# A mixture-of-experts loop on one core: order of the first projection's weight units in the 128-row blocks

## Chip, core and metric

The kernel runs on one core of a Trainium2 chip. The metric is the device time of one execution in microseconds; the median of three executions before the change was 1361.11 us (1359.87 to 1364.28).

## The reference

One layer of a hybrid decoder: 528 prompt and 8 sample tokens (536 in all) of width 1024 go through a mixer (a diagonal state-space model beside a short convolution), then through a mixture of experts, and a last norm. The mixer takes the first 260 us and is not touched. The experts, per token and for the four best of 32 experts:

```
gu = xe @ w_gate_up[e] + b_gate_up[e]          # 1024 -> 2048
gate, up = gu[:, :D_FF], gu[:, D_FF:]
gate = jnp.minimum(gate, SWIGLU_LIMIT)
up = jnp.clip(up, -SWIGLU_LIMIT, SWIGLU_LIMIT)
h = gate * jax.nn.sigmoid(SWIGLU_ALPHA * gate) * (up + 1.0)
return h @ w_down[e] + b_down[e]               # 1024 -> 1024
```

All is float32. An expert's weights are 8 MB of gate_up and 4 MB of down, and all 32 experts are used, so the loop moves all of them once.

## The kernel before

**Blocks.** After the router has ranked the experts by load, the loop handles 33 positions. A *wide* block takes up to 128 tokens of one expert, a *small* block 64, the last (*quarter*) block 32. The order is: one wide block (`wide_first` and the like), then 6 pairs of small and wide, one more small, a wide (the 15th position), then 8 pairs of wide and small, a last wide, and the quarter block, which has the weights of the last wide block. That is 17 wide blocks and 15 small ones.

**Weights.** An expert's weights come in 8 loads from the sync queue (SP, L1080): loads 0 to 3 bring gate_up, 2 MB each, rows 2j and 2j+1 of eight (k), for both halves of the gate and up columns, into `ring_lo`; loads 4 to 7 bring down, 1 MB each, into `w_out`. There is room for one expert: load j of the next expert overwrites load j of this one, so SP waits until this block has used it. Behind a wide block it waits for the semaphore `w_lo` (DVE has made the low part, so the raw weights are free); behind a small block for `s_used` (PE's matmuls), as small matmuls read `ring_lo` itself. `landed[j]` tells that load j is there.

**A wide block** is 24 *units*: 16 of gate_up (8 rows k, 2 halves of the hidden columns) and 8 of down. For each unit ACT makes `w_hi`, a rounded copy of the raw weights (`split`, L1958), DVE makes `w_lo`, the rest (`split`, L2314), and PE forms three products for each of two column blocks, x_hi w_hi + x_hi w_lo + x_lo w_hi (`products`, L2125), so 6 matmuls of 512 columns. Six slots hold `w_hi` and `w_lo`; ACT may run six units ahead of PE (`w_used`). `at(j, first)` gives the row and half of unit j. In all but the first block it goes half by half: units 0 to 7 are half 0 with k = 0 to 7, units 8 to 15 half 1. In the first block it goes row by row: both halves of k = 0, then of k = 1, and so on.

```
def at(j, first):
    return (j // 2, j % 2) if first else (j % KD, j // KD)
```

When all eight units of a half are done, ACT applies the gated activation (`gated`, L1977) and DVE the clip and product (`swiglu`, L2332 and L2335); PE transposes the hidden half (`h_transposes`, L2115), ACT and DVE make h_hi and h_lo (`take_h`, L1981 and L2327), and four units of down can run. All this is written out by hand as positions in each engine's list of units. Before: activation of half 0 after 8 units used, placed ahead of split 13 on ACT and DVE; transposes ahead of unit 12 on PE; take_h ahead of split 17. Half 1: after 16 units, ahead of split 20; transposes ahead of unit 18; take_h ahead of split 22. In the first block: activation of half 0 after 15 units, ahead of split 20, transposes ahead of unit 16.

**Loads behind a wide block** (`load_behind_wide`) wait for `w_lo` 10, 12, 14, ..., 24 within the block; behind the first block for 4, 8, 12, 16, 18, ..., 24.

**Between blocks.** In the small block ACT makes splits 0 and 1 of the next wide block, then x_hi of its tokens (`take_x`, L1963), and so on up to split 5; DVE follows with w_lo and x_lo (L2320). PE begins a wide block when x_lo is there. In a wide block DVE, ahead of split 11, makes the row numbers of the next block's tokens (`next_slots`), and GpSimd gathers them (L1883); PE transposes them ahead of unit 20, with the bias of the next block. A scatter with addition (L1891) stores each block's result.

Of the kernel before, what the change touches and what calls it, by code (L numbers as in the profile page):

```python
# [14 lines left out]
F32 = mybir.dt.float32  # L15
# [40 lines left out]
Q_TILES = TOK // Q_SLOTS + 1  # L56
UNITS = 24
LOADS = 8
SLOTS = 6
# [1673 lines left out]
def experts(nc, a, out, scratch, stack, sb, sem, bank, keep, mid, tb, landed):  # L1733
# [88 lines left out]
    def _(sp):  # L1822
# [9 lines left out]

        def load_behind_wide(e, q, lq, small=False, first=False):
# [10 lines left out]

        load_behind_wide(expert_at(sp, 1), 1, 0, True, first=True)
        with sp.Fori(0, EARLY - 1) as i:
# [101 lines left out]
    def _(act):  # L1948
        def split(q, lq, j, first=False):

            k, half = at(j, first)
# [6 lines left out]
            nc.scalar.activation(high(j), raw(j, first), ACT.Copy).then_inc(s["w_hi"], 1)  # L1958

# [33 lines left out]
        def wide(q, side, lq, next_parts):  # L1993
            for j in range(SLOTS, UNITS):
                if j == 13:
                    gated(q, lq, 0, 8)
                elif j == 17:
                    take_h(q, 0)
                elif j == 20:
                    gated(q, lq, 1, 16)  # L2000
                elif j == 22:
                    take_h(q, 1)
                split(q, lq, j)
            wide_end(q, side, lq, next_parts)

        def wide_first():

            for j in range(1, UNITS):
                if j == 20:
                    gated(0, 0, 0, 15)  # L2010
                elif j == 21:
                    gated(0, 0, 1, 16)
                elif j == 22:
                    take_h(0, 0)
                elif j == 23:
                    take_h(0, 1)
                split(0, 0, j, first=True)
            wide_end(0, 0, 0, 2)

        def wide_end(q, side, lq, next_parts):  # L2020
# [41 lines left out]
        act.sem_inc(s["y_free"], 1)  # L2062
        wide_first()
        with act.Fori(0, EARLY - 1) as i:
# [31 lines left out]
    def _(pe):  # L2096
# [20 lines left out]

        def products(lq, j, first_block=False):

            k, half = at(j, first_block)  # L2120
# [32 lines left out]

        def wide(q, lq, e_next, next_parts, first=False):
            pe.wait_ge(s["x_lo"], lq + 1)
            for j in range(UNITS):
                if j == 6:
                    select(e_next, q + 1)
                if j == (16 if first else 12):
                    h_transposes(q, 0)  # L2160
# [6 lines left out]
                if j == 20:  # L2167
# [6 lines left out]
                    else:  # L2174
                        set_bias_quarter(q + 1)
                products(lq, j, first)

# [89 lines left out]

        wide(0, 0, expert_at(pe, 1), 2, first=True)
        with pe.Fori(0, EARLY - 1) as i:
# [12 lines left out]
    def _(dve):  # L2282
# [27 lines left out]

        def split(lq, j, first=False):

            dve.wait_ge(s["w_hi"], UNITS * lq + (j + 1))
            v.tensor_tensor(low(j), raw(j, first), high(j).bitcast(F32), ALU.subtract).then_inc(s["w_lo"], 1)  # L2314

# [13 lines left out]

        def swiglu(q, lq, half, used):  # L2330
            dve.wait_ge(s["w_used"], UNITS * lq + used)
            v.tensor_scalar(u_sb, bank[2 * half + 1][:], LIMIT + 1.0, 1.0 - LIMIT, ALU.min, ALU.max).then_inc(s["clip"], 1)  # L2332
# [21 lines left out]

        def wide_first(e_next):

            pick(e_next, zero[:, 0:1], 2)
            for j in range(SLOTS, UNITS):
                if j == 11:
                    next_slots(0, 0, 2, 0, blocks_back=0)  # L2360
                if j == 20:
                    swiglu(0, 0, 0, 15)
                elif j == 21:
                    take_h(0, 0)
                    swiglu(0, 0, 1, 16)
                elif j == 23:
                    take_h(0, 1)
                split(0, j, first=True)

        def wide(q, side, lq, e_next, base, next_parts, next_sq=None):  # L2370

            pick(e_next, base, next_parts)
            for j in range(SLOTS, UNITS):
                if j == 11:
                    next_slots(q, side, next_parts, next_sq)
                if j == 13:
                    swiglu(q, lq, 0, 8)
                elif j == 17:
                    take_h(q, 0)
                elif j == 20:  # L2380
                    swiglu(q, lq, 1, 16)
                elif j == 22:
                    take_h(q, 1)
# [33 lines left out]
        for j in range(1, SLOTS):  # L2417
            split(0, j, first=True)
        wide_first(expert_at(dve, 1))
        with dve.Fori(0, EARLY - 1) as i:  # L2420
# [70 lines left out]
```

## Time and profile before

| | |
|---|---|
| median of three executions | 1361.11 us (1359.87 to 1364.28) |
| the profiled execution | 1362.96 us |
| its span, first to last instruction | 1361.2 us |
| TensorE busy, matmuls | 1252.1 us (92%) |
| VectorE busy | 830.2 us (61%) |
| ScalarE busy | 604.5 us (44%) |
| moved by DMA | 457.12 MB, 336 GB/s over the span |

Durations come from the profiled execution. Busy shares are averages over stages: the mixer and router up to some 274 us, the expert loop to some 1340 us, the last norm and the stores after that. In the profile L2125 is a line of the kernel; PE is TensorE's matmuls, PEld its weight loads, ACT ScalarE, DVE VectorE, POOL GpSimd, and SPq the queue from which SP issues its transfers. The granted TensorE clock (PEclk) is a fraction of full speed: 1.00 is 2.4 GHz, 0.50 is 1.2 GHz. The DMA share is the mean busy share of the 16 DMA engines; as packets overlap a little at their ends, it reads 1.01 when they are busy all the time.

### The profile page before, as it was taken

Reading aid. Unit: us, or ns where it says so; the run is one execution under the profiler, and the core shown is the slowest. Engines: PE = TensorE matmul, PEld = TensorE weight load, DVE = VectorE, ACT = ScalarE, POOL = GpSimd, SP = SyncE. Lnnn points to the kernel's source line nnn. Section 1 sums busy time; section 2 is a strip of 40 time slices with the busy share of each in tenths; the row PEclk is TensorE's granted clock in tenths of the full one; section 3 lists DMA queues with packets and bytes.
Section 4 is the critical chain, followed back from the end, with each engine's and each line's share of the span. In section 5 each row is a group of like instructions: output and inputs, shape, how many; then the busy total and the mean of one; then the engine's idle time right before and its main releaser. Section 6 shows DMA issues by size and latency. Waiting matters only on the chain.

```text
span 1361.2 us, 19018 instructions
## 1 busy us (share of the span) xinstructions
PE 1252.1 (92%) x6184; PEld 804.1 (59%) x6185; DVE 830.2 (61%) x1352; ACT 604.5 (44%) x826; POOL 140.9 (10%) x157
## 2 busy tenths in 40 slices
PE   7999999889898989989898999989898989998992
PEld 5888854464646464646465865565656464746461
DVE  3896668682828273746465956474738383837373
ACT  4011342472626363544445845362636262636352
POOL 8100020010010101001010000000000001010100
PEclk9999999889999999999999999999999999999996
DMA  9610276498999999999999999999999999999924
GB/s 320 86 36 1 80 258 254 154 344 324 416 408 419 406 417 399 421 398 417 396 393 404 400 383 417 391 415 389 411 396 417 386 418 392 421 388 423 395 95 145
DMA packets 67331, 457.12 MB, mean 336 GB/s; under 512 B 15917, under 2 KB 19509, under 8 KB 34521
## 3 DMA queue, kind: packets, MB, share of 16 engines
q1 hardware_dynamic: 56344, 435.28, 78.5%
q0 software_dynamic: 10944, 21.30, 6.7%
q8 instruction: 24, 0.39, 0.1%
q14 instruction: 19, 0.15, 0.0%
HBM read 440.26 MB, written 23.50 MB: 341 GB/s over the span
## 4 chain that ended last, share of the span: by engine, by line
PE 41%; DMA 21%; DVE 11%; issue 4%; ACT 2%; DVEq 0%; SPq 0%; ACTq 0%; POOLq 0%
PE bank L2125 21%; DMA ring_lo<-in_w_gate_up 20%; PE bank L2181 16%; DVE w_lo L2314 7%; PE bank L2115 1%; ACT w_hi L1958 1%; DVE cmix L2335 1%; DVE cmix L2332 1%; PE bank L2108 1%; PE bank L2211 1%; PE bank L2201 0%; ACT cmix L1977 0%; PE bank L2229 0%; PE bank L2150 0%; DMA x<-token_sums 0%
## 5 line engine op out<-in xcount | busy, mean ns | idle before, releaser
L2314 DVE TENSOR_TENSOR w_lo<-ring_lo,w_hi 128x1024 fp32r<-128x1024 f32 x271 | 316.1, 1219 | 140.7 <-ACT w_hi L1958 140.7
L1958 ACT ACTIVATE w_hi<-ring_lo 128x1024 fp32r<-128x1024 f32 x271 | 268.1, 1049 | 122.9 <-DMA ring_lo<-in_w_gate_up 110.2
L2125 PE MATMUL bank<-w_hi,x_hi 128*128 128x512 f32 x544 | 179.4, 412 | 50.2 <-DVE w_lo L2314 47.7
L2181 PE MATMUL bank<-ring_lo,x_s 128*64 128x512 f32 x960 | 215.9, 597 | 0.0
L2125 PE MATMUL bank<-w_lo,x_hi 128*128 128x512 f32 x544 | 172.6, 399 | 0.0
L2125 PE MATMUL bank<-w_hi,x_lo 128*128 128x512 f32 x544 | 171.4, 397 | 0.0
L2314 DVE TENSOR_TENSOR w_lo<-w_out,w_hi 128x1024 fp32r<-128x1024 f32 x136 | 160.1, 1216 | 2.6 <-ACT w_hi L1958 2.4
L2125 PEld LDWEIGHTS bank<-w_hi,x_hi 128*128 128x128 f32 x544 | 100.3, 194 | 88.2 <-DVE w_lo L2314 55.4
L1958 ACT ACTIVATE w_hi<-w_out 128x1024 fp32r<-128x1024 f32 x136 | 138.4, 1054 | 11.3 <-PE bank L2125 11.3
L2181 PEld LDWEIGHTS bank<-ring_lo,x_s 128*64 128x64 f32 x960 | 64.9, 137 | 118.8 <-issue 116.6
L1891 POOL DMA_INDIRECT token_sums<-ymix,row_cur x33 | 52.4, 1588 | 735.8 <-ACT ymix L1988 735.8
L2125 PEld LDWEIGHTS bank<-w_lo,x_hi 128*128 128x128 f32 x544 | 105.0, 193 | 23.3
L2125 PEld LDWEIGHTS bank<-w_hi,x_lo 128*128 128x128 f32 x544 | 104.6, 192 | 23.3
L2340 DVE TENSOR_SCALAR cmix<-bank 128x256 f32<-128x256 f32 x30 | 12.7, 424 | 165.3 <-ACT cmix L2040 165.3
L2192 PE MATMUL bank<-w_out,h_s 128*64 128x512 f32 x480 | 112.2, 598 | 0.0
L2125 PE MATMUL bank<-w_hi,h_hi 128*128 128x512 f32 x272 | 88.3, 406 | 2.1 <-DVE h_lo L2327 2.1
L2125 PE MATMUL bank<-w_lo,h_hi 128*128 128x512 f32 x272 | 84.7, 393 | 0.0
L2125 PE MATMUL bank<-w_hi,h_lo 128*128 128x512 f32 x272 | 84.3, 391 | 0.0
L2040 ACT ACTIVATE cmix<-bank 128x256 f32<-128x256 f32 x30 | 11.5, 384 | 151.8 <-PE bank L2181 151.8
L1988 ACT ACTIVATE ymix<-bank,gate_cur 128x512 f32<-128x512 f32 (+1 forms) x50 | 32.0, 675 | 93.3 <-PE bank L2125 87.8
L2294 DVE TENSOR_REDUCE sel<-bank 128x2 f32<-128x6 f32 x33 | 5.4, 164 | 107.6 <-PE bank L2101 105.7
L553 PE MATMUL bank<-hT,ring_lo 128*128 128x272 f32 x224 | 69.6, 392 | 0.0
(443 smaller groups left out, 1409.7 us busy)
## 6 DMA issues: line engine op xcount, KB each, us to landing
ring_lo<-in_w_gate_up SPq DMA_DIRECT2D x128, 2048.0 KB, 12.9
w_out<-in_w_down SPq DMA_DIRECT2D x128, 1024.0 KB, 17.3
ring_lo<-in_w_in SPq DMA_DIRECT2D x3, 2048.0 KB, 21.1
w_out<-in_w_out SPq DMA_DIRECT2D x2, 2048.0 KB, 8.9
x<-in_x_prompt SPq DMA_DIRECT2D x6, 512.0 KB, 11.8
bias<-bias_rows SPq DMA_DIRECT2D x132, 3.0 KB
ring_lo<-in_w_in SPq DMA_DIRECT2D x2, 1024.0 KB, 11.1
token_sums<-x SPq DMA_DIRECT2D x4, 512.0 KB
```

The costliest lines, as they stand in the source:

```text
L553: last = nc.tensor.matmul(hi[:, 0:REST], w_k(ORDER[n], k), hT[:, k, HALF:TOK], start=(k == 0), stop=(k == KD - 1))
L1891: nc.gpsimd.indirect_dma_start(row_parts["acc", parts], bass.IndirectOffsetOnAxis(ap=row_cur[:, side:side + 1].bitcast(U32), axis=0), yo[: ...
L1958: nc.scalar.activation(high(j), raw(j, first), ACT.Copy).then_inc(s["w_hi"], 1)
L1988: last = nc.scalar.activation(yo[:, h * 512:h * 512 + n], bank[4 + h][:, 0:n], ACT.Copy, scale=gate_cur[:, side:side + 1])
L2108: last = nc.tensor.transpose(bank[6 + k // 4][:, (k % 4) * P:(k % 4 + 1) * P], xg[:, k * P:(k + 1) * P], ident[:])
L2115: last = nc.tensor.transpose(bank[6 + half][:, k * P:(k + 1) * P], h_sb[:, c:c + 2 * P - 1:2], ident[:])
L2125: last = nc.tensor.matmul(bank[b + u][:], v[:, k, :], part(j)[:, u, :], start=(j == 16 and first), stop=(k == KD - 1 and part is high and ...
L2181: last = nc.tensor.matmul(bank[2 * half][64 * u:64 * u + 64, :], x_s[:, k % 4, 64 * (k // 4):64 * (k // 4) + 64], gu[:, k, :, half, 256 * ...
L2192: last = nc.tensor.matmul(bank[4][64 * u:64 * u + 64, :], h_s[:, 2 * half + c, 64 * u0:64 * u0 + 64], ring_hi[:, k, 512 * u:512 * u + 512] ...
L2211: last = nc.tensor.matmul(bank[0][32 * c:32 * c + 32, :], x_s[:, k % 2, 32 * (k // 2):32 * (k // 2) + 32], gu[:, k, :, c // 2, 256 * (c % ...
L2314: v.tensor_tensor(low(j), raw(j, first), high(j).bitcast(F32), ALU.subtract).then_inc(s["w_lo"], 1)
L2332: v.tensor_scalar(u_sb, bank[2 * half + 1][:], LIMIT + 1.0, 1.0 - LIMIT, ALU.min, ALU.max).then_inc(s["clip"], 1)
```

## The change

Wide blocks, the first among them, take one order of units from a table: both halves of k = 0 to 3 in turn (units 0 to 7), then half 0 with k = 4 to 7 (units 8 to 11), then half 1 with k = 4 to 7 (units 12 to 15). With it move the activation of half 0 (after 12 units used; ahead of split 17 on ACT and DVE), its transposes (ahead of unit 14), its take_h (ahead of split 20), the activation of half 1 (ahead of split 21) and its take_h (ahead of split 23). Loads behind a wide block wait for w_lo 4, 8, 14, 16, 18, 20, 22, 24. The first block's functions of its own fall away. Small and quarter blocks stay as they are.

```diff
+SWEEP = [(k, half) for k in range(4) for half in range(2)] + [(k, half) for half in range(2) for k in range(4, 8)]
...
-    def at(j, first):
-
-        return (j // 2, j % 2) if first else (j % KD, j // KD)
-
-    def raw(j, first=False):
+    def raw(j):
 
         if j < 16:
-            k, half = at(j, first)
+            k, half = SWEEP[j]
...
-                sp.wait_ge(s["w_lo"], UNITS * lq + (4 + 4 * j if first and j < 4 else 10 + 2 * j))
+                sp.wait_ge(s["w_lo"], UNITS * lq + (4, 8, 14, 16, 18, 20, 22, 24)[j])
...
-            elif j < 16 and half == 0 and k % 2 == 0:
-                act.wait_ge(landed[k // 2], 16 * q + 16)
-            if not first or j >= SLOTS:
+            elif j < 16 and SWEEP[j][1] == 0 and SWEEP[j][0] % 2 == 0:
+                act.wait_ge(landed[SWEEP[j][0] // 2], 16 * q + 16)
+            if not first:
...
-        def gated(q, lq, half, used):
-            act.wait_ge(s["w_used"], UNITS * lq + used)
+        def gated(q, lq, half):
+            act.wait_ge(s["w_used"], UNITS * lq + (12, 16)[half])
...
             for j in range(SLOTS, UNITS):
-                if j == 13:
-                    gated(q, lq, 0, 8)
-                elif j == 17:
+                if j == 17:
+                    gated(q, lq, 0)
+                elif j == 20:
                     take_h(q, 0)
-                elif j == 20:
-                    gated(q, lq, 1, 16)
-                elif j == 22:
+                elif j == 21:
+                    gated(q, lq, 1)
+                elif j == 23:
                     take_h(q, 1)
                 split(q, lq, j)
...
-                if j == (16 if first else 12):
+                if j == 14:
                     h_transposes(q, 0)
...
                 if j == 11:
-                    next_slots(q, side, next_parts, next_sq)
-                if j == 13:
-                    swiglu(q, lq, 0, 8)
+                    next_slots(q, side, next_parts, next_sq, blocks_back)
                 elif j == 17:
+                    swiglu(q, lq, 0)
+                elif j == 20:
                     take_h(q, 0)
-                elif j == 20:
-                    swiglu(q, lq, 1, 16)
-                elif j == 22:
+                elif j == 21:
+                    swiglu(q, lq, 1)
+                elif j == 23:
                     take_h(q, 1)
                 split(lq, j)
```

## Rows read from the trace of the kernel before

**Rows 1.** The list of waits: engine line, waited for, us in total, times, longest.
```profile
ACT w_hi L1958 <- DMA ring_lo<-in_w_gate_up: 110.2, 51, 3.3
...
PE bank L2125 <- DVE w_lo L2314: 47.7, 30, 2.1
```
**Rows 2.** Busy time by stretch: the loop, its first pair; then PEclk, DMA share, GB/s.
```profile
core 0: us, PE busy (x) PEld busy (x) DVE busy (x) ACT busy (x) POOL busy (x), PEclk, DMA share, GB/s
331.24:1272.66 941.42, 882.78 (x4119) 547.98 (x4117) 553.08 (x695) 457.72 (x565) 78.52 (x58) 0.99 1.00 405
331.24:395.39 64.15, 59.94 (x284) 36.55 (x282) 37.08 (x47) 30.43 (x39) 5.40 (x4) 1.00 1.01 411
```
**Rows 3.** The same view, stretches of 4 us with dry DMA engines.
```profile
318.00:322.00 4.00, 4.00 (x25) 1.32 (x23) 0.38 (x2) 0.00 (x0) 2.68 (x2) 1.00 0.28 48
812.00:816.00 4.00, 4.00 (x20) 1.37 (x18) 0.85 (x2) 0.77 (x2) 0.00 (x0) 1.00 0.70 183
1006.00:1010.00 4.00, 4.00 (x20) 1.32 (x16) 0.85 (x2) 0.38 (x1) 0.00 (x0) 1.00 0.71 210
```
**Rows 4.** Timeline of the sync queue: start, length of the run of issues.
```profile
325.50 6.07 SPq L1080 DMA_DIRECT2D ring_lo<-in_w_gate_up  x4
...
484.13 9.37 SPq L1080 DMA_DIRECT2D ring_lo<-in_w_gate_up  x4
...
518.75 6.07 SPq L1080 DMA_DIRECT2D ring_lo<-in_w_gate_up  x4
```
**Rows 5.** Timeline of PE, one wide block; in brackets idle before and releaser.
```profile
468.65 0.73 PE L2125 MATMUL bank<-w_hi,x_hi 128*128 128x512 f32 x2
...
480.61 0.73 PE L2125 MATMUL bank<-w_hi,x_hi 128*128 128x512 f32 x2 [1.94 <-DVE w_lo L2314]
...
499.52 0.75 PE L2115 MATMUL bank<-ident,cmix 128*128 128x128 f32 x4 [0.92 <-DVE cmix L2335]
...
509.40 2.80 PE L2181 MATMUL bank<-ring_lo,x_s 128*64 128x512 f32 x12
```
**Rows 6.** Timelines of ACT and DVE, the same block.
```profile
463.33 2.01 ACT L1958 ACTIVATE w_hi<-ring_lo 128x1024 fp32r<-128x1024 f32 x2
...
478.24 6.75 ACT L1958 ACTIVATE w_hi<-ring_lo 128x1024 fp32r<-128x1024 f32 x7 [3.12 <-DMA ring_lo<-in_w_gate_up]
...
466.70 1.28 DVE L2320 TENSOR_TENSOR x_lo<-bank,x_hi 128x512 fp32r<-128x512 f32 x2
```
**Rows 7.** Timeline of PE, the second of two wide blocks in a row.
```profile
769.88 0.61 PE L2125 MATMUL bank<-w_hi,x_hi 128*128 128x512 f32 x2
...
804.89 2.80 PE L2181 MATMUL bank<-ring_lo,x_s 128*64 128x512 f32 x12
```
**Rows 8.** Chain that ended last, in order of time: start, us, what, matmuls.
```profile
741.05 10.09 PE bank L2125 x36
751.61 8.21 PE bank L2125 x36
```
**Rows 9.** The page's part 5: DVE's splits of gate_up weights.
```profile
L2314 DVE TENSOR_TENSOR w_lo<-ring_lo,w_hi 128x1024 fp32r<-128x1024 f32 x271 | 316.1, 1219 | 140.7 <-ACT w_hi L1958 140.7
```
**Rows 10.** Gather of tokens, L1883: one issue on POOL's timeline; landing of all.
```profile
486.88 1.19 POOL L1883 DMA_INDIRECT ymix<-ffn_in,idx_next  x1 [13.64 <-DVE idx_next L2304]
...
DMA to landing us min/median/max: 2.9/8.6/11.0
```
**Rows 11.** Timeline of PE, end of the first wide block.
```profile
299.20 0.74 PE L2115 MATMUL bank<-ident,cmix 128*128 128x128 f32 x4 [1.02 <-DVE cmix L2335]
...
302.05 1.22 PE L2125 MATMUL bank<-w_hi,h_hi 128*128 128x512 f32 x2 [2.10 <-DVE h_lo L2327]
...
316.15 2.80 PE L2181 MATMUL bank<-ring_lo,x_s 128*64 128x512 f32 x12
```
**Rows 12.** Timeline of PE, the last wide block.
```profile
1281.37 0.72 PE L2125 MATMUL bank<-w_hi,x_hi 128*128 128x512 f32 x2
...
1292.87 0.73 PE L2125 MATMUL bank<-w_hi,x_hi 128*128 128x512 f32 x2 [2.04 <-DVE w_lo L2314]
...
1321.52 3.64 PE L2211 MATMUL bank<-ring_lo,x_s 128*32 128x512 f32 x32
```

More of the change, by code:

```diff
@@ L1831, in bias_rows_small, with load_behind_wide @@
                 bias_load_small(sp, scratch, tb, e, c).then_inc(t["bias_in"], 16)
-        def load_behind_wide(e, q, lq, small=False, first=False):
+        def load_behind_wide(e, q, lq, small=False):
             (bias_rows_small if small else bias_rows)(e, q)
             for j in range(LOADS):
-                sp.wait_ge(s["w_lo"], UNITS * lq + (4 + 4 * j if first and j < 4 else 10 + 2 * j))
+                sp.wait_ge(s["w_lo"], UNITS * lq + (4, 8, 14, 16, 18, 20, 22, 24)[j])
                 weight_load(sp, a, keep, mid, e, j).then_inc(landed[j], 16)
@@ L1843, in load_behind_small @@
                 weight_load(sp, a, keep, mid, e, j).then_inc(landed[j], 16)
-        load_behind_wide(expert_at(sp, 1), 1, 0, True, first=True)
+        load_behind_wide(expert_at(sp, 1), 1, 0, True)
         with sp.Fori(0, EARLY - 1) as i:
@@ L1949, in split @@
         def split(q, lq, j, first=False):
-            k, half = at(j, first)
             if j >= 16 and j % 2 == 0:
                 act.wait_ge(landed[j // 2 - 4], 16 * q + 16)
-            elif j < 16 and half == 0 and k % 2 == 0:
-                act.wait_ge(landed[k // 2], 16 * q + 16)
-            if not first or j >= SLOTS:
+            elif j < 16 and SWEEP[j][1] == 0 and SWEEP[j][0] % 2 == 0:
+                act.wait_ge(landed[SWEEP[j][0] // 2], 16 * q + 16)
+            if not first:
                 act.wait_ge(s["w_used"], UNITS * lq + (j + 1 - SLOTS))
-            nc.scalar.activation(high(j), raw(j, first), ACT.Copy).then_inc(s["w_hi"], 1)
+            nc.scalar.activation(high(j), raw(j), ACT.Copy).then_inc(s["w_hi"], 1)
         def take_x(q):
@@ L1994, in wide @@
             for j in range(SLOTS, UNITS):
-                if j == 13:
-                    gated(q, lq, 0, 8)
-                elif j == 17:
+                if j == 17:
+                    gated(q, lq, 0)
+                elif j == 20:
                     take_h(q, 0)
-                elif j == 20:
-                    gated(q, lq, 1, 16)
-                elif j == 22:
+                elif j == 21:
+                    gated(q, lq, 1)
+                elif j == 23:
                     take_h(q, 1)
                 split(q, lq, j)
[L2004 to L2012, printed above, removed]
-                elif j == 22:
[L2014 to L2020, printed above, removed]
             if next_parts == 2:
@@ L2062, in _ @@
         act.sem_inc(s["y_free"], 1)
-        wide_first()
+        for j in range(1, SLOTS):
+            split(0, 0, j, first=True)
+        wide(0, 0, 0, 2)
         with act.Fori(0, EARLY - 1) as i:
@@ L2116, in h_transposes, with products @@
             last.then_inc(s["hT_psum"], 1)
-        def products(lq, j, first_block=False):
-            k, half = at(j, first_block)
+        def products(lq, j):
+            k, half = SWEEP[j] if j < 16 else (0, 0)
             v_hi, v_lo, k, b = (x_hi, x_lo, k, 2 * half) if j < 16 else (h_hi, h_lo, j - 16, 4)
@@ L2152, in set_bias_small, with wide @@
             last.then_inc(s["bias_used"], 1)
-        def wide(q, lq, e_next, next_parts, first=False):
+        def wide(q, lq, e_next, next_parts):
             pe.wait_ge(s["x_lo"], lq + 1)
@@ L2175, in wide @@
                         set_bias_quarter(q + 1)
-                products(lq, j, first)
+                products(lq, j)
         def small_gate_up(sq, half, k):
@@ L2266, in over @@
             quarter(b + NPOS, b + PAIRS + 1, b + NPOS, over_expert(pe, b + 1))
-        wide(0, 0, expert_at(pe, 1), 2, first=True)
+        wide(0, 0, expert_at(pe, 1), 2)
         with pe.Fori(0, EARLY - 1) as i:
@@ L2309, in keep_slots, with split @@
             dve.wait_ge(s["curd"], q + 1)
-        def split(lq, j, first=False):
+        def split(lq, j):
             dve.wait_ge(s["w_hi"], UNITS * lq + (j + 1))
-            v.tensor_tensor(low(j), raw(j, first), high(j).bitcast(F32), ALU.subtract).then_inc(s["w_lo"], 1)
+            v.tensor_tensor(low(j), raw(j), high(j).bitcast(F32), ALU.subtract).then_inc(s["w_lo"], 1)
         def take_x(lq):
@@ L2328, in take_h, with swiglu @@
                             h_hi[:, c, :].rearrange("p k t -> p (k t)").bitcast(F32), ALU.subtract).then_inc(s["h_lo"], 1)
-        def swiglu(q, lq, half, used):
-            dve.wait_ge(s["w_used"], UNITS * lq + used)
+        def swiglu(q, lq, half):
+            dve.wait_ge(s["w_used"], UNITS * lq + (12, 16)[half])
             v.tensor_scalar(u_sb, bank[2 * half + 1][:], LIMIT + 1.0, 1.0 - LIMIT, ALU.min, ALU.max).then_inc(s["clip"], 1)
@@ L2353, in next_slots, with wide @@
                 part_row(sq, parts)
[L2355 to L2370, printed above, removed]
+        def wide(q, side, lq, e_next, base, next_parts, next_sq=None, blocks_back=2):
             pick(e_next, base, next_parts)
@@ L2417, in _ @@
         for j in range(1, SLOTS):
-            split(0, j, first=True)
-        wide_first(expert_at(dve, 1))
+            split(0, j)
+        wide(0, 0, 0, expert_at(dve, 1), zero[:, 0:1], 2, 0, blocks_back=0)
         with dve.Fori(0, EARLY - 1) as i:
```

1 line of the change is left out of this document (removed).

## The prediction

> **What bounds the kernel now.** I read the waits first, then the stretches of the expert loop one pair of blocks (a wide one and a small one) at a time, then one wide block on each engine, then the two ends of the loop.
>
> The list of waits names one cause: the ACT split that makes w_hi waits 110.2 us in all for gate_up weights, 51 times, up to three a wide block, and PE waits 47.7 us for the w_lo that follows [rows 1]. That looks like a large prize. The stretches say otherwise: in the first pair of the loop the DMA share is 1.01 and 411 GB/s move, while PE is busy 59.94 of 64.15 us [rows 2]. So the weights' traffic sets the pace, PE has some 4.2 us a pair to spare, and a wait that is taken off PE there gives nothing by itself. But over the whole loop, 331 to 1273 us, the rate is 405, not 411, and the share 0.99 [rows 2]; and there are stretches in which the DMA engines run dry: 0.28 at 318 us, 0.70 at 812, 0.71 at 1006 [rows 3]. The reader is to see what stands at their ends: the sync queue issues the four gate_up loads of a wide block's expert at 325.50, at 518.75 (in a full pair) and so on [rows 4], each after the small block before has used the ring rows that they overwrite. The dry stretches are the DMA engines waiting for PE, one block late. So three places are open to the change: the first block, the dry stretches, and the end, where no load is left to hide PE.
>
> **Why a wide block is long.** Its first matmul is at 468.65 us and the small block's at 509.40, so 40.75 us; PE waits 1.94 us ahead of unit 6 and 0.92 ahead of the second half's transposes [rows 5]. Half by half, units 0 to 7 need rows k = 0 to 7, so the fourth load must have landed for unit 6; ACT gets it at 478.24 [rows 6]. A wide block whose weights lay ready ran from 769.88 to 804.89, 35.01 us [rows 7]. The same 24 units either way: 6 units take 8.21 us at full clock, 1.37 each [rows 8].
>
> **The change, part by part.**
>
> *Order of units.* No matmul, split or byte is added. The fourth load is first needed by unit 10, not 6. From its arrival at 478.24, unit 10 can now stand where unit 6 stood, 4 x 1.37 = 5.5 us further on. Then another wait comes last: PE can't start before x_lo, done at 466.70 + 1.28 = 467.98, made behind splits 0 and 1 (from 463.33) and so behind the first load [rows 6]. From 468.65 a block without weight waits ends at 468.65 + 35.01 = 503.7, not 509.4. I take that end, since it is bound by rows, not the 5.5.
>
> *Later activation and transposes.* Half 0's gate is complete after unit 12 (counting from 1; before, 8), the PE transposes stand ahead of unit 14 (before, 12), the use at 16. This is the spacing that the second half has now: complete after 16, transposes ahead of 18, use at 20. That cost 0.92 us in one block [rows 5] and nothing in the block that ran through [rows 7]. In the second half swiglu moves behind one more DVE split, 1.22 us [rows 9]. So a half costs between 0 and 0.92 + 1.22 = 2.1 us; I take 0.4 for the block, near the block that ran through, because there too the splits were ahead of PE; ends 0 and 4.2. A wide block: 35.4 us.
>
> *Earlier loads.* The sync queue waits for w_lo 4, 8, 14, 16 in place of 10, 12, 14, 16; the third and fourth are as late as now, the down loads too. Loads go into a queue that is full, in the same order, so they land no earlier there; they cost nothing, and fill it where it ran dry. The gather of the next block's rows is behind DVE's split 10, which the fourth load frees: now at 486.88, then some 4.4 us earlier, about 482.5; it lands in 8.6 us, at most 11.0 [rows 10], so by 493.5. PE needs it ahead of unit 20, at 503.7 + 0.4 less four units (5.5) and 0.9 for its transposes and the bias: 497.7. Covered by 4 us.
>
> *First block.* It was row by row already; its loss is at its end, where half 0's activation came only after unit 15: PE waits 1.02 and 2.10 us, and the weights' matmuls after that start cold [rows 11]. From the end of gate_up (299.20 - 1.02 = 298.18) to the small block (316.15) are 17.97 us. Afterwards: 8 units of 1.37, two transposes of 0.5, 0.9 for x and bias, and 0.6 of stall, together 13.5. Gain 4.5 us, which moves the restart of the loads from 325.50 to 321.0. Against it the third load of that block waits for 14 units, not 12, 2.7 us, hidden by the queue and by the small block, which needs its last rows later. As the first scatter then overlaps the last loads, I take **4.2**; bounds 2 and 4.5.
>
> *Loop.* At 411 GB/s the bytes of the 941.42 us would take 941.42 x 405/411 = 927.7, so 13.7 us are lost to dry stretches; with rounding of both rates 11.4 to 16. With wide blocks 5.3 us shorter, each small block releases the ring rows some 5 us sooner, and the dry stretches (0.29 to 0.30 of 4 us each, [rows 3]) are shorter than that. I take **12.5**, most of it; bounds 0 (if the lower rate is due to the kind of traffic) and 15.
>
> *End.* After the last load only PE counts: the last wide block goes from 1281.37 to 1321.52, with 2.04 us of wait at unit 6 [rows 12], 40.15 us. It becomes 35.4: **4.7**, less 0.3 for a cold start in some runs of the block (below). Bounds 2.8 (cold start, 1.9) and 6. Taken 4.4.
>
> Sum: 4.2 + 12.5 + 4.4 = 21.1 us. The profiled execution took 1362.96 with a span of 1361.2; it stands 1.85 above the median, so it goes from 1362.96 to about 1341.9, and the median from 1361.11 to **1340**.
>
> The spare time doesn't vanish in the loop: PE then waits some 4 us in one piece at each wide block's start, for the first load, not in pieces of 1 to 2. After such waits the granted clock fell at times to the lower level, 1.2 GHz: 36 matmuls took 10.09 us there where 36 took 8.21 [rows 8], 1.9 more. In the loop the spare time of PE (64.15 - 59.94) covers that; at the end it doesn't. The Trainium skill, "TensorE: Matmul & The Clock Gate", section "Loop structure matters more than you think", speaks against the change here: waits for a DMA between bursts of matmuls make the next ones run cold, and it advises all k of one output tile in one go, the order of before. The rows bear out the price, not yet that it falls due each time; by the rule the end gains 1.9 us less and the median is some 1342.
>
> **Rivals.**
> 1. *Only the ends gain.* 405 against 411 is the mix of small and large packets, not dryness; then 4.2 + 4.4 = 8.6 and 1352.5. For it: the share is still 0.99 over the loop. Against: the dry stretches stand just before the loads' issue. The Trainium skill, "DMA: Bandwidth & Descriptors", section "Bandwidth", lets the HBM side bind at about 358 GB/s for a core and would have no dry time to give; the trace's 411 doesn't agree. Chance 0.16.
> 2. *No change.* The wait returns elsewhere in the first and the last block too, as x_lo or gathered rows that come late: gains under 4 us, about 1359. Against: four microseconds of cover above. Chance 0.06.
> 3. *Slower.* The activation of half 0 and that of half 1 now stand close together on DVE, behind splits. If each half stalls PE as the first block did, 1.02 + 2.10 and 1.9 for a cold clock, that is 10 us a wide block. A pair of 59.94 busy us then takes 69.9, 5.8 above 64.15; over 14 pairs 81, and 5 more at the end, 4 at the start: about 1450. It decides from 4.2 us of stall a pair on; with one half stalled (5.0), the pair is 65.0 and the whole some 1368. Against: the spacing that ran without a stall [rows 7]. Chance 0.06.
>
> That the change doesn't do what it says: the order is written out by hand in all queues from one table; nothing decides at run time. I give it nothing of its own.
>
> **How the numbers follow.** Forecast with its sizes, 0.70: its bounds give 1361.1 - (4.5 + 15 + 6) = 1335.6 and, with half the loop's term (6), 2 and 2.8, 1350. Rival 1, 0.16, at 1352.5. So 1334 to 1354, a microsecond or two beyond each, holds about 0.83. A measurement of this kernel tells about 0.3%, 4 us, from no change: faster by more 0.87, within 0.06, slower 0.07; the 0.02 that no case holds is shared between the outer two.
>
> **What would show it.** Right: in the loop's second half the DMA share of a pair is 1.00 or 1.01 and the rate near 411; the first load of the small block's expert is issued within 6 us of the wide block's first matmul, not 15.5 (484.13 - 468.65, [rows 4, 5]); no PE wait ahead of unit 6, one of 3 to 5 us ahead of unit 0, for x_lo; wide block 35 to 37 us where it has its weights; the load after the first small block issued at 321; the last wide block some 5 us shorter. Wrong: the whole loop still at 405 GB/s (rival 1); PE waits for h or h_lo over 2 us in every block (rival 3); or waits for gathered rows ahead of unit 20 (rival 2).

## The result, and the profile after

Over four executions each, the median goes from 1361.95 to 1353.53 us; the ratio is 0.9936, interval 0.9915 to 0.9957. The change makes the kernel 8.4 us faster. The forecast was 21 us, and the time lies at the upper edge of the range, a microsecond from what rival 1 gave (1352.5). The profiled span went from 1361.2 to 1351.8 us.

Where the 9.4 us of the span lie is read first from the sync queue's timeline. Columns: start, length of the run of issues, queue and line, operation. Of the kernel after: the first block and the small one behind it, a full pair of the first half, the start of a pair of the second half.

```profile
275.65 15.59 SPq L1081 DMA_DIRECT2D ring_lo<-in_w_gate_up  x4
...
319.24 6.07 SPq L1081 DMA_DIRECT2D ring_lo<-in_w_gate_up  x4
...
445.52 6.07 SPq L1081 DMA_DIRECT2D ring_lo<-in_w_gate_up  x4
452.97 7.57 SPq L1081 DMA_DIRECT2D w_out<-in_w_down  x4
461.57 1.62 SPq L1091 DMA_DIRECT2D bias<-bias_rows  x4
464.29 17.72 SPq L1081 DMA_DIRECT2D ring_lo<-in_w_gate_up  x4
...
1000.14 6.07 SPq L1081 DMA_DIRECT2D ring_lo<-in_w_gate_up  x4
```

The first load behind the first small block starts at 319.24, where it was 325.50 [rows 4]: 6.3 us. About 2.2 of them had been there before the first block began: the first issue of its loads is at 275.65, before at 277.82, and over the kernels of this study, which up to there differ by a few small DVE operations at most, at 275.5 to 278.6. So the first block gave 4.1. Of the other steps the queue shows what was meant: the loads of the small block's expert start 2.3 us after the wide block's first matmul (464.29 against 462.01, next fence but one), not 15.5 us.

Busy time by stretch, same columns as [rows 2]: the loop from the issue at 319.24 to that of the last wide block's first load at 1257.07, two pairs, and the last microseconds before the issue at 1000.14.

```profile
319.24:1257.07 937.83, 886.43 (x4119) 553.25 (x4117) 552.20 (x695) 464.57 (x564) 84.72 (x58) 0.98 0.99 406
445.52:510.09 64.57, 61.16 (x284) 37.70 (x282) 37.01 (x47) 31.38 (x38) 5.89 (x4) 0.97 1.01 413
940.10:1005.88 65.78, 60.90 (x284) 37.78 (x282) 37.20 (x47) 30.54 (x39) 5.89 (x4) 0.97 0.98 399
994.00:995.00 1.00, 1.00 (x6) 0.29 (x4) 0.22 (x2) 0.00 (x0) 0.74 (x1) 1.00 1.00 418
996.00:997.00 1.00, 1.00 (x8) 0.36 (x6) 0.00 (x0) 0.00 (x0) 0.19 (x1) 1.00 0.75 242
998.00:999.00 1.00, 1.00 (x8) 0.35 (x6) 0.29 (x1) 0.38 (x1) 0.00 (x0) 1.00 0.63 148
1000.00:1001.00 1.00, 1.00 (x6) 0.25 (x2) 0.00 (x0) 0.00 (x0) 0.00 (x0) 1.00 0.32 102
```

The loop takes 937.83 us at 406 GB/s, against 941.42 at 405 [rows 2]: 3.6 us where 12.5 were forecast. The second-half pair is at a share of 0.98 and 399 GB/s. And the dry stretch is still there. Look at its shape: the share does not fall from 1 to 0, it goes down as a staircase, 1.00, 0.75, 0.63, 0.32, for six microseconds. The share is a mean over 16 DMA engines. If all ran out together it would drop at once; so some run out early and others still work when the next loads come. The records of the DMA packets, each with its start and length, say it directly. Counted from them, 16 or more packets are under way up to 995.5 us, some 11 at 997, 8 to 10 at 999 and 3 to 6 just before 1001; from 998 on most of the large ones are 4 KB rows of the queue of the gathers and scatters. With each packet that is missing to 16 taken as one idle engine, an engine was idle over the loop for 15.5 us on average in before and for 17.0 in after. From 3 us into the loop on, at no moment were all idle: in before never fewer than 4 packets were under way, and fewer than 8 for 0.6 us in all. So the change won no dry time back. What its loop gained is packets of 8 and 16 KB that took less time, 865.5 us an engine and not 870.2 (rest_only, below, 865.7; first_only 869.1); why they did, no run shows.

One wide block on PE; in brackets the idle time ahead and what ended it (same pair as the queue's rows, answering to [rows 5]).

```profile
462.01 0.86 PE L2106 MATMUL bank<-w_hi,x_hi 128*128 128x512 f32 x2 [1.98 <-DVE x_lo L2301]
484.02 0.75 PE L2096 MATMUL bank<-ident,cmix 128*128 128x128 f32 x4 [0.83 <-DVE cmix L2316]
488.11 0.72 PE L2106 MATMUL bank<-w_hi,h_hi 128*128 128x512 f32 x2 [0.60 <-DVE h_lo L2308]
...
500.74 1.51 PE L2162 MATMUL bank<-ring_lo,x_s 128*64 128x512 f32 x6
```

No wait stands ahead of unit 6 any more; 0.83 and 0.60 us stand ahead of the transposes and the down units. The block takes 500.74 - 462.01 = 38.7 us, against 40.75; 35.4 were forecast. ACT's waits for gate_up loads fell from 110.2 us [rows 1] to 75.7, the first row here, and PE's wait moved to x_lo (two of the costliest groups of the page after, idle time last, and a row of its DMA issues; behind them that row of the page before):

```profile
L1954 ACT ACTIVATE w_hi<-ring_lo 128x1024 fp32r<-128x1024 f32 x271 | 271.1, 1052 | 102.0 <-DMA ring_lo<-in_w_gate_up 75.7
...
L2106 PE MATMUL bank<-w_hi,x_hi 128*128 128x512 f32 x544 | 180.3, 414 | 28.1 <-DVE x_lo L2301 25.5
...
ring_lo<-in_w_gate_up SPq DMA_DIRECT2D x128, 2048.0 KB, 21.2
```

```profile
ring_lo<-in_w_gate_up SPq DMA_DIRECT2D x128, 2048.0 KB, 12.9
```

The last number of these two rows is the median from issue to landing: 12.9 us before, 21.2 now. The loads are issued earlier and lie in the queue longer; they do not land earlier. A third of the waits is gone from the list and the loop is 3.6 us shorter, 0.4%.

The last wide block, followed as the chain of work that ended last (start, length, what):

```profile
1262.81 20.24 DMA ring_lo<-in_w_gate_up
...
1283.07 1.07 ACT w_hi L1954
...
1285.31 0.15 DVE row_cur L2288
...
1286.00 0.22 DVE idx_next L2285
1286.22 4.14 DVE w_lo L2295 x4
...
1290.67 2.36 DVE w_lo L2295 x2
1293.03 0.61 DVE cmix L2313
...
1293.66 0.70 DVE cmix L2316
...
1294.41 0.74 PE bank L2096 x4
1295.15 7.07 PE bank L2106 x24
```

The fourth load still sets the end, but by another way than before: 20.24 us in the queue, then the splits behind it on DVE, five small operations for the next block's row numbers (1285.31 to 1286.22), six more splits, the clip and product of half 0, and only then PE's transposes, for which PE has waited 2.24 us. It had no lack of units: splits 14 and 15 were done by 1291.9 (the last end of five splits in DVE's timeline) and PE stood at the transposes from 1292.2 on, since its list has them ahead of unit 14. Whether another place in the list would have saved the wait no run shows. From the fourth load to the quarter block are 1311.77 - 1283.07 = 28.7 us, where it was 31.0 (1290.51 to 1321.52 [rows 12]).

So the span's 9.4 us are made up as follows. The fourth load of the last wide block arrives 7.4 us earlier (1283.07, not 1290.51): 2.2 from ahead of the loop, 4.1 from the first block, 3.6 from the loop, less 2.4, since that load is 2.4 us longer under way from the issue of the first (26.0 us from 1257.07; 23.6 before, from 1266.92). Behind its arrival 2.3 us are won up to the quarter block and 0.3 lost after it.

### The profile page after: what moved, and what is told of

Read it like the earlier page. It is cut to its first block, busy times and chain, and to the rows that moved or that the text cites. A ratio compares the mean times of both kernels' runs of the same rounds, so it can differ in the third digit from the quotient of the medians.

```text
span 1351.8 us, 19018 instructions
## 1 busy us (share of the span) xinstructions
PE 1252.5 (93%) x6184; PEld 807.9 (60%) x6185; DVE 827.5 (61%) x1352; ACT 611.3 (45%) x826; POOL 147.8 (11%) x157
## 4 chain that ended last, share of the span: by engine, by line
PE 45%; DMA 18%; DVE 10%; issue 4%; ACT 3%; DVEq 0%; SPq 0%; ACTq 0%; POOLq 0%
PE bank L2106 28%; DMA ring_lo<-in_w_gate_up 17%; PE bank L2162 13%; DVE w_lo L2295 7%; ACT w_hi L1954 2%; PE bank L2096 1%; DVE cmix L2313 1%; DVE x_lo L2301 1%; PE bank L2089 1%; DVE h_lo L2308 1%; ACT cmix L1973 1%; PE bank L2192 1%; PE bank L2173 1%; PE bank L2210 0%; PE bank L2131 0%
## 5 line engine op out<-in xcount | busy, mean ns | idle before, releaser
L1954 ACT ACTIVATE w_hi<-ring_lo 128x1024 fp32r<-128x1024 f32 x271 | 271.1, 1052 | 102.0 <-DMA ring_lo<-in_w_gate_up 75.7
L2106 PE MATMUL bank<-w_hi,x_hi 128*128 128x512 f32 x544 | 180.3, 414 | 28.1 <-DVE x_lo L2301 25.5
L2106 PE MATMUL bank<-w_lo,x_hi 128*128 128x512 f32 x544 | 176.0, 406 | 0.0
L1888 POOL DMA_INDIRECT token_sums<-ymix,row_cur x33 | 59.0, 1789 | 759.9 <-ACT ymix L1984 759.9
## 6 DMA issues: line engine op xcount, KB each, us to landing
ring_lo<-in_w_gate_up SPq DMA_DIRECT2D x128, 2048.0 KB, 21.2
```

Source lines behind the costliest of these rows:

```text
L1888: nc.gpsimd.indirect_dma_start(row_parts["acc", parts], bass.IndirectOffsetOnAxis(ap=row_cur[:, side:side + 1].bitcast(U32), axis=0), yo[: ...
L1954: nc.scalar.activation(high(j), raw(j), ACT.Copy).then_inc(s["w_hi"], 1)
```

## The experiments

Two theories stood for the loop. **Uneven engines:** the loads of a block are complete when the fullest of the 16 DMA engines is done; the gather and the scatter put whole rows of tokens on those engines that serve the partitions in use, and a wide block with fewer than 128 tokens fills the low partitions alone. **Compute cycle:** the period runs from a block's first load over its fourth to DVE and PE, the small block and the next issue, and is bound by work on PE and DVE that the order did not shorten enough.

The loop's time in this table is taken in each trace as above, from the issue of the first gate_up load behind the first small block to that of the last wide block's first load, with the rate of that stretch. The loops of before and first_only, which are the same, differ by 1.0 us, those of after and rest_only by 0.2; so much is noise of single traces. Before was timed again beside the others: its median was 1361.27 beside first_only to after_spread, 1362.22 beside the next three and 1361.47 beside the last two; each ratio is to its own.

| kernel | median us | ratio, interval | loop us | GB/s |
|---|---|---|---|---|
| before | 1361.95 | | 941.42 | 405 |
| after | 1353.53 | 0.9936, 0.9915 to 0.9957 | 937.83 | 406 |
| first_only | 1356.32 | 0.9967, 0.9954 to 0.9980 | 940.40 | 405 |
| rest_only | 1357.54 | 0.9975, 0.9964 to 0.9987 | 938.07 | 406 |
| after_two | 1349.25 | 0.9919, 0.9900 to 0.9938 | 935.80 | 407 |
| after_spread | 1340.57 | 0.9850, 0.9829 to 0.9870 | 923.97 | 412 |
| before_spread | 1348.95 | 0.9916, 0.9888 to 0.9945 | 928.29 | 410 |
| after_reverse | 1347.05 | 0.9897, 0.9872 to 0.9922 | 931.15 | 409 |
| after_spread_slots | 1337.93 | 0.9823, 0.9798 to 0.9848 | 922.31 | 413 |
| after_nobias | 1345.96 | 0.9886, 0.9868 to 0.9904 | 930.02 | 409 |
| after_reverse_nobias | 1347.25 | 0.9899, 0.9883 to 0.9916 | 931.43 | 408 |

### The change taken apart: first_only, rest_only

first_only gives the first block the new order, its activations and its loads, and leaves the other blocks as before; rest_only is the reverse.

```diff
 first_only, against before
-        return (j // 2, j % 2) if first else (j % KD, j // KD)
+        return SWEEP[j] if first else (j % KD, j // KD)
 rest_only, against before
-        return (j // 2, j % 2) if first else (j % KD, j // KD)
+        return (j // 2, j % 2) if first else SWEEP[j]
```

> Only the first wide block takes the new order and positions; the other 16 stay half by half. Two theories of why the loop gave nothing: (U) the 16 DMA engines are unevenly loaded, the fullest one sets the pace of the loop, and the dry stretches are engines that have run out while others still work; (C) the loop's period is a cycle through compute: issue of a wide block's first load, arrival of its fourth, DVE and PE to the end of the block, the small block, the next issue; the dry stretches are that cycle's slack on the DMA engines. Both expect here the first block's 4.1 us alone: first loads behind the first small block issued 4 to 5 us sooner relative to the first matmul, median 4 us (3 to 5) below the kernel before, about 0.997 of it. Under U the gain is kept to the end; under C too.

> The first block stays row by row with its old positions; the other 16 wide blocks take the new order. What the loop and the end give by themselves: by the traces of the two kernels 1.1 and 2.4 us, so 3.5 us (2 to 5) below the kernel before, under U and C alike. If instead it is over 8 us faster, the two parts do not add and the accounting by the ends is wrong.

Measured: 1356.32, 4.95 us below its before, and 1357.54, 3.7 below. Together 8.7, the whole of the change (8.4). More than half of what the change brings comes from one block of 33. In rest_only the loop is as in after (938.07 against 937.83), in first_only as in before (940.40 against 941.42): the later wide blocks bring some 3 us in the loop together.

### Less PE work: after_two

The third product (x_lo with w_hi) of all wide blocks is left out: four matmuls a unit, not six.

```diff
-            for first, (v, part) in ((True, (v_hi, high)), (False, (v_hi, low)), (False, (v_lo, high))):
+            for first, (v, part) in ((True, (v_hi, high)), (False, (v_hi, low))):
```

> Leaves out the third product (x_lo w_hi, h_lo w_hi) of every unit of a wide block, so PE has 4 matmuls for 6, about 11 us less in each of 17 wide blocks; weights, transfers, splits and waits stay. U: pairs of the loop stay at 64 to 66 us, DMA share as it is, and only the two ends gain, first block 4 to 8 us and last block 2 to 6: 1339 to 1347. C: the cycle gets shorter by what PE held of it; pairs of the second half fall to the 63.2 us that the bytes take at 411 GB/s, 1.5 us each over 9 pairs and 2 in the double block, on top of the ends: 1325 to 1334.

Measured: 1349.25, which is outside both forecasts, 2 us above the range that the uneven engines gave and 15 above that of the other theory. The row of the loop, which answers to the first of after:

```profile
318.01:1253.81 935.80, 791.46 (x3399) 445.57 (x3397) 551.46 (x695) 457.48 (x564) 84.75 (x58) 0.91 0.99 407
```

PE's busy time falls from 886 to 791 us and the loop by 2.0. So PE's work, which the prediction had as the cause of the dry stretches, is not what the loop waits for. DVE's work, the other half of the compute cycle, is untouched here (552.20 and 551.46 us); the next runs bear on it, with as much of it and a shorter loop.

### The tokens spread over the partitions: after_spread, before_spread

A block's tokens stand at partition c of a table of slot numbers. Here the table is permuted, once, so that consecutive tokens go to partitions eight apart (within 64 in a small block, whose rows come in two halves, 64 apart). The same rows are gathered and scattered, and nothing else changes but two small copies ahead of the loop.

```diff
-            v.tensor_copy(tb["iota_h"][:].rearrange("p (h c) -> p h c", h=2), iota_i[:, 0:S_SLOTS].unsqueeze(1).to_broadcast([P, 2, S_SLOTS]))
+            for h in range(2):
+                v.tensor_copy(tb["iota_h"][:, h * S_SLOTS:(h + 1) * S_SLOTS].rearrange("p (e a c) -> p e a c", e=8, a=2),
+                              iota_i[:, 0:S_SLOTS].rearrange("p (c a e) -> p e a c", e=8, a=2))
...
+            for c in range(2):
+                done(v.tensor_copy(tb["iota_s"][:].rearrange("p (e a b c) -> p e a b c", e=16, a=2, b=2)[:, :, :, :, c],
+                                   iota_i[:, 64 * c:64 * c + 64].rearrange("p (b a e) -> p e a b", e=16, a=2)))
```

> The same work, but tokens of a wide or small block no longer fill partitions 0, 1, 2, ... in order of rank: rank r goes to a partition such that ranks in a row lie 8 partitions apart, so the rows of gathers and scatters spread over all 16 groups of 8 partitions. Two more small DVE copies ahead of the loop, 0.5 us. U: the stretches with a falling DMA share before each wide block's first load get short, the fourth load arrives 2 to 4 us sooner after its issue, pairs of the second half fall from about 65 to 63 to 64 us: 1336 to 1346. C: nothing but the copies, 1352 to 1355.

> The order of before, with the tokens of a block spread over the 128 (64) partitions as in after_spread. Uneven engines: the dry stretches of before have the same cause, so the loop loses its 405 GB/s for 410 to 412 and goes from 941.4 to 926 to 931 us; the ends stay as they were, so 1345 to 1351, that is 10 to 16 under before, and the order is worth 5 to 10 us on top, about as much as without the spreading (8.4). Compute cycle (the order opens a window that the spreading then fills): half by half the loop is bound by its wide blocks, so it stays over 937 us and the time at 1356 to 1361.

Measured: 1340.57 and 1348.95, both where the uneven engines had them. For each of the two, its loop, and the microseconds just ahead of the issue of a wide block's first load (991.56 in after_spread, which stands first; 1000.53 in before_spread):

```profile
320.69:1244.66 923.97, 878.43 (x4119) 549.17 (x4117) 553.12 (x695) 459.05 (x564) 84.17 (x58) 0.99 1.01 412
...
986.00:987.00 1.00, 1.00 (x8) 0.36 (x6) 0.00 (x0) 0.00 (x0) 0.61 (x2) 1.00 1.08 451
987.00:988.00 1.00, 1.00 (x8) 0.35 (x6) 0.00 (x0) 0.00 (x0) 0.61 (x1) 1.00 1.00 418
988.00:989.00 1.00, 1.00 (x6) 0.29 (x4) 0.00 (x0) 0.00 (x0) 0.00 (x0) 1.00 1.00 418
989.00:990.00 1.00, 1.00 (x8) 0.36 (x6) 0.00 (x0) 0.29 (x1) 0.00 (x0) 1.00 1.03 344
990.00:991.00 1.00, 1.00 (x8) 0.36 (x6) 0.84 (x2) 0.10 (x1) 0.00 (x0) 1.00 1.03 336
```

```profile
325.42:1253.71 928.29, 882.87 (x4119) 549.39 (x4117) 553.08 (x695) 457.46 (x564) 78.46 (x58) 0.99 1.00 410
...
996.00:1000.00 4.00, 4.00 (x22) 1.33 (x20) 0.85 (x2) 0.38 (x1) 0.58 (x1) 1.00 1.03 357
```

The staircase is gone: the share is 1.00 or more in these rows, up to the issue. By the packets an engine was idle for 6.0 us of the loop on average in after_spread and for 8.1 in before_spread, where it had been 17.0 and 15.5. A single 4 KB row got no cheaper (0.236 us on average in after_spread, 0.232 in after); so a dearer row is not what the spreading took away. Spreading brings 13.9 us of loop under the new order and 13.1 under the old; the 13.7 that the prediction had counted as dry time were really there to take, but the order of units was not what took them. On top of the spreading the order is worth about what it is worth without it: 8.4 us by the medians, 9.0 by the ratios.

### The other end of the partitions: after_reverse

Tokens fill the partitions from 127 downwards (a small block from 63).

```diff
+                v.tensor_scalar(tb["iota_h"][:, h * S_SLOTS:(h + 1) * S_SLOTS], iota_i[:, 0:S_SLOTS], -1.0, float(S_SLOTS - 1), ALU.mult, ALU.add)
...
+            done(v.tensor_scalar(tb["iota_s"][:], iota_i[:], -1.0, float(P - 1), ALU.mult, ALU.add))
```

> The order of after, with a block's tokens at the other end of the partitions (the first at 127, downwards; 63 in a small block), so as unevenly spread as in after, but in another place and another order. Uneven engines: nothing to win, loop 934 to 942 us, the time 1350 to 1357, since other engines are now the full ones. If after_spread won for another reason (the order of the rows in memory, two extra DVE operations, later scatters), a part of its 13 us comes here too: below 1348.

Measured: 1347.05, loop 931.15. This missed: half of the gain of spreading comes by turning the tokens round, which makes them no more even. Its dry stretches are still there (0.69 just ahead of the issue at 995.46; by the packets an engine was idle for 12.8 us of the loop on average), though over the loop the share is 1.00:

```profile
319.56:1250.71 931.15, 880.74 (x4119) 550.37 (x4117) 552.49 (x695) 461.47 (x564) 84.71 (x58) 0.99 1.00 409
...
988.00:992.00 4.00, 4.00 (x25) 1.28 (x23) 0.38 (x2) 0.00 (x0) 2.63 (x2) 1.00 1.02 424
992.00:996.00 4.00, 4.00 (x20) 1.15 (x16) 0.85 (x2) 0.38 (x1) 0.00 (x0) 1.00 0.69 206
```

So either the engines of the low partitions had something more to carry, or the first theory was not the whole of it. What else comes with every block and goes to few engines is the bias: four loads of 3 KB, three rows each.

### Without the bias loads: after_nobias, after_reverse_nobias

```diff
             sp.wait_ge(s["bias_used"], q)
-            for c in range(4):
-                bias_load(sp, scratch, tb, e, c).then_inc(t["bias_in"], 16)
+            sp.sem_inc(t["bias_in"], 64)
```

> after, with the bias loads of the blocks behind the first left out (all later blocks add the first one's biases; SP sets the semaphore itself). after_reverse, whose rows lie just as close together, but at the other end of the partitions, was 6.5 us faster than after. Theory A, the low partitions' engines have something more to do than the others, the four bias loads of 3 rows that come with each block: without them those engines are freed, so after falls to 1345 to 1349, the loop to 930 to 933 us. Theory B, the reversal won by something else (order of the rows in time or in memory): the bias is 0.1% of the bytes, so 1351 to 1355, loop 936 to 939 us.

> after_reverse, with the same bias loads left out. Theory A: its full engines are not those of the bias loads, so nothing changes, 1345 to 1348. Theory B: nothing changes either. If the bias loads cost by something else than their engine (their place in SP's queue), both kernels gain the same, and this one comes below 1344.

Measured: 1345.96 and 1347.25. Leaving out 12 KB a block takes 7.6 us off after (6.8 by the ratios) and nothing off after_reverse (1347.05). The two loops, in this order:

```profile
319.58:1249.60 930.02, 878.93 (x4119) 549.16 (x4117) 553.03 (x695) 459.25 (x564) 84.24 (x58) 0.99 1.00 409
```

```profile
320.38:1251.81 931.43, 883.45 (x4119) 552.78 (x4117) 552.83 (x695) 460.88 (x564) 84.72 (x58) 0.98 1.00 408
```

Both are where theory A had them. It is no matter of bytes: after's loop gains 7.8 us, and 29 blocks' bias loads are issued in it, so 0.27 us a block, where 12 KB at 406 GB/s take 0.03. An estimate: on a single one of 16 engines (406/16 = 25.4 GB/s) they would take 0.48. The measured value lies between the two. By the packets, 3.4 of the 7.8 us are less idle time (13.5 us in after_nobias); 3.0 are packets of weights and tokens that took less time each, which theory A does not have and no run explains. Nor is it the place of the loads in the queue, which after_reverse has too. In after the bias rows come on top of the tokens' rows, on engines that are the last anyway; in after_reverse they lie on engines with time to spare. The Trainium skill, "DMA: Bandwidth & Descriptors", says why they would: by its section "Why a DMA increments its semaphore by 16 and not by 1" a load from SP runs on the largest number of engines, up to 16, that divides its outermost size, and on the lowest-numbered ones, so three here. Its section "The descriptor swizzle" gives, for a 1 MiB transfer to 128 partitions, partitions 0 to 63 to engines 0 to 7 and 64 to 127 to the others. By that, four rows a block come to each of three engines; a 1 KB packet of these loads took 0.047 us in the trace of after, so 0.19 us, an estimate. The runs agree in which end of the partitions is hurt, and show 0.27. Three engines fit the trace too: behind each bias load its semaphore is updated four times, once within half a microsecond of the issue and three times some 20 us later, where a 2 MB load's gets 16 updates. Which three they are no run shows.

### Row numbers one split earlier: after_spread_slots

DVE makes the next block's row numbers ahead of its split 10, not 11, so not in the burst behind the fourth load.

```diff
-                if j == 11:
+                if j == 10:
                     next_slots(q, side, next_parts, next_sq, blocks_back)
```

> after_spread, with the row numbers of the next block's tokens made by DVE ahead of its split 10, not 11, so that this microsecond lies before the fourth load lands and not in the burst of splits behind it. If the end of the run is set by that burst (fourth load to the quarter block 28.7 us in after, where a block that had its weights left 25.5), the last wide block ends up to 1 us earlier and the time is 1339 to 1340.6; the loop by the uneven engines stays at 924 us. By the compute cycle each pair gains up to 1 us, so 1325 to 1333.

Measured: 1337.93, 2.6 us under after_spread, a little more than expected; the intervals of the two ratios overlap. The term that it was made for is there: from the fourth load to the quarter block 27.02 us (1271.62 to 1298.64), where after_spread has 27.86 (1270.40 to 1298.26). The loop is 1.7 us shorter, not much more than two traces of one loop differ by; and the quarter block's down products took 3.66 us where they took 5.35 in after and after_spread, which goes with the granted clock (below); that the edit brought it no run shows. So of the 2.6 us the runs show 0.8 as the edit's at the end. It is the fastest kernel of the study, 24 us under before.

## Why the prediction was wrong

**What failed is the loop's term, 12.5 us.** "The dry stretches are the DMA engines waiting for PE, one block late" was read from a mean. A share of 0.70 over 4 us was taken as engines all idle for 30% of it, and the rows of one microsecond, which show a staircase in before too, were not asked for. For the stretch that [rows 3] has with 0.71 (the issue is at 1009.07):

```profile
1006.00:1007.00 1.00, 1.00 (x6) 0.29 (x4) 0.00 (x0) 0.00 (x0) 0.00 (x0) 1.00 0.93 344
1007.00:1008.00 1.00, 1.00 (x8) 0.43 (x6) 0.37 (x1) 0.38 (x1) 0.00 (x0) 1.00 0.77 181
1008.00:1009.00 1.00, 1.00 (x8) 0.29 (x5) 0.48 (x2) 0.00 (x0) 0.00 (x0) 1.00 0.61 164
1009.00:1010.00 1.00, 1.00 (x6) 0.32 (x2) 0.00 (x0) 0.00 (x0) 0.00 (x0) 1.00 0.53 151
```

The issue, which waits for PE, does end a dry stretch. But some engines work through it, and by the runs it is their rows that the loop waits for: the engines that have run out wait, in effect, for the fullest. Cutting the waits on PE brought 3.6 us of loop, cutting a third of PE's work in wide blocks 2.0 more, making the rows even 13.9. The bound of 0 had been put down to "the kind of traffic"; that was nearer, and the kind was where the rows land.

**Rival 1 gave the right time by a wrong reason.** It had only the ends gaining, 8.6 us. Measured: the first block 4.1 to 4.95, and 3.7 for all the other blocks, loop and end together. The mix of packet sizes, its cause for 405 against 411, doesn't hold: after_spread moves the same packets at 412.

**Right: the first block.** 4.2 forecast; 4.1 in the trace of after and 4.95 by the medians of first_only. Its stalls of 1.02 and 2.10 [rows 11] became these:

```profile
293.27 0.75 PE L2096 MATMUL bank<-ident,cmix 128*128 128x128 f32 x4 [0.51 <-DVE cmix L2316]
297.27 0.73 PE L2106 MATMUL bank<-w_hi,h_hi 128*128 128x512 f32 x2 [0.52 <-DVE h_lo L2308]
...
309.90 2.80 PE L2162 MATMUL bank<-ring_lo,x_s 128*64 128x512 f32 x12
```

**Right in kind, wrong in size: the end, 4.4 us.** Behind the last load 2.3 us were won. The last wide block was to shrink from 40.15 to 35.4 us; it takes 1311.77 - 1272.58 = 39.2. Two terms were mis-sized. "A block without weight waits ends at" start + 35.01 was taken from a block whose weights lay ready [rows 7], but here the fourth load came 10.5 us after the first matmul (1283.07 - 1272.58), and what follows it takes 28.7 us, not the 25.9 that the forecast's own times implied (from 478.24 to 503.7 + 0.4). And the later activation, "I take 0.4 for the block" from bounds of 0 and 4.2, cost 2.24 us there, 2.44 in a block of the second half (973.35) and 22.3 over the 16 blocks that waited. The clip and product of half 0 stand on DVE behind seven splits, 10 to 16, which in the new order all stand behind the fourth load, and the row numbers stand between them. The step had weighed the spacing in units of PE and not the burst on DVE that feeds it.

**Right: where the waits went.** No wait ahead of unit 6; x_lo next, 0.95 to 2.58 us (3 to 5 forecast; 25.5 in 13 times over the run); the gather, which never came late; the loads that "go into a queue that is full", now 21.2 us old when they land. Rival 3's stalls are there, but at 0.5 to 2.6 us ahead of the transposes of one half; its point of decision, 4.2 us a pair, wasn't reached.

**The cold clock.** PE waited 1.98 us ahead of the block at 462.01, and its first 36 matmuls took 10.05 us where the next 36 took 8.31 (the rows count a few small ones with them):

```profile
462.01:472.06 10.05, 10.05 (x42) 7.98 (x42) 9.73 (x9) 6.79 (x8) 2.07 (x1) 0.83 1.01 402
472.18:480.49 8.31, 8.31 (x37) 6.88 (x38) 6.59 (x11) 7.01 (x7) 1.19 (x1) 1.00 1.03 428
```

The granted clock is 0.83 in the first stretch, so part of it was at the lower level, 1.2 GHz, and 1.00 in the second. That is the price of [rows 8] again, 1.7 us. What the Trainium skill says in "TensorE: Matmul & The Clock Gate" ("Loop structure matters more than you think"), that a DMA wait ahead of matmuls makes them run cold, the trace bears out here, behind x_lo, which waits for the first load; but with PE's work not the loop's limit (after_two) it is not seen to cost anything in the loop, as foreseen.

## What to carry to other kernels

Where the mean DMA share dips ahead of an issue, look at it microsecond by microsecond before counting it as idle time: a staircase means that some engines have run out while others still work, and here neither the order of the compute nor earlier issues won it back. Spread what is gathered and scattered by rows over all partitions, and try what small loads of few rows cost by leaving them out: here they cost something only while the tokens' rows filled the low partitions. When an order is changed to take a wait off one engine, write down what the late load then releases in one burst on the next engine and what stands in line behind it.

## What had not been expected of the hardware

- Twelve kilobytes a block, in four loads of three rows, cost 0.27 us a block (7.6 us a run) while the loop's share read 0.99, and nothing when the tokens' rows lay at other partitions.
- The gathers and scatters, all in a queue that takes 6.7% of the engines' time by the page of after, decide 13 us of 1354 by the place of their rows alone. Neither the views nor the packets' records tell the 16 engines apart, so which of them serves which partition was not seen, and that the rows pile up on the engines of the low partitions is inferred; the spreading, the bias loads and the number of packets under way agree with it, and the reversal does once the bias loads are counted.
- The clock doesn't follow from the length of the last wait alone. The quarter block's 64 down products took 5.35 us in after and 3.66 in after_spread_slots, behind waits of the same length:

```profile
1320.75 0.51 PE L2203 MATMUL bank<-ident,cmix 128*128 128x128 f32 x2 [1.62 <-DVE cmix L2375]
1321.79 5.35 PE L2210 MATMUL bank<-w_out,h_s 128*32 128x256 f32 x64 [0.53 <-ACT h_s L2036]
```

```profile
1307.68 0.51 PE L2208 MATMUL bank<-ident,cmix 128*128 128x128 f32 x2 [1.63 <-DVE cmix L2380]
1308.72 3.66 PE L2215 MATMUL bank<-w_out,h_s 128*32 128x256 f32 x64 [0.54 <-ACT h_s L2041]
```

The granted clock was 0.68 in the one stretch and 1.00 in the other.
